# A planned kernel for an 8-core decoder trunk: an order of its own for each engine, banks by planned time, a new beginning and new planned durations

## What was changed

- VectorE, ScalarE and GpSimd each go through the steps sorted by the time at which the plan starts them on that engine; TensorE and SyncE keep the order of the list. `fit` puts a step into the first gap of an engine that is long enough (on ScalarE only where the function tables that are loaded there do), instead of behind everything laid so far. Eight kinds of steps are fences that nothing passes.
- The free PSUM banks are sorted by the planned time of their release, and a step that takes banks is planned no sooner than that.
- At the beginning the first block of x is loaded before all else, in eight pieces of 256 KB; the weights of the first layer wait for it, and most of them for the second block. All loads and stores of x have an event for each piece. Mixer A starts on a block once h of that block is there, not of all five.
- The reciprocal root of the norm stays in its PSUM bank and VectorE reads it there, instead of in an SBUF tile.
- The durations of nearly all steps, the hop between engines and the price of a table load are other numbers.

The diff, cut:

```diff
--- before.py
+++ after.py
...
-    "nsq": "A.6", "nmm": "P.23", "nfin": "A1.25 V5.9", "lora": "P1.85 A.9 V.85", "lorb": "A.6 V.4",
-    "p1": "P.6", "pt": "A1.4", "p2": "G2.1", "p3": "V1.75", "p4": "A1.25", "p5": "G.2",
-    "k0": "P1.85", "k1": "A.9|V.1", "kx": "V.75", "k2": "A.72", "ks": "P.25", "k3": "A1.25", "k4": "V.75",
...
+    "nsq": "A.64", "nmm": "P.3", "nfin": "A1.12 V4.7", "lora": "P1.8 A.8 V.82", "lorb": "A.65 V.5",
+    "p1": "P.32", "pt": "A1.32", "p2": "G2.3", "p3": "V1.3", "p4": "A1.15", "p5": "G.41",
+    "k0": "P1.8", "k1": "A.85|V.1", "kx": "V.75", "k2": "A.72", "ks": "P.3", "k3": "A1.15", "k4": "V.75",
...
-HOP = 0.2
-SWITCH = 1.28
+HOPS = dict(P=0.2, A=0.13, V=0.15, G=0.15)
+DRAIN = 0.0
+BANKT = 0.01
+FENCES = ("init", "even", "wopen", "evenout", "oddload", "evenload", "odd", "finish")
+SWITCH = 1.41
 LOAD = 14.0
+FIRST, ARRIVE = 5.0, 1.2
...
+        self.busy = {x: [] for x in "AVG"}
+        self.floor = dict.fromkeys("AVG", 0.0)
+        self.ended = 0.0
...
-        return len(self.open_banks) >= n
+        if len(self.open_banks) < n:
+            return False
+        if BANKT:
+            self.open_banks.sort(key=lambda b: self.left.get(b, 0.0))
+            self.since = max(self.since, self.left.get(self.open_banks[n - 1], 0.0) - BANKT)
+        return True
...
-        self.left.update((b[0], max(self.at["A"], self.at["V"])) for b in banks)
+        self.left.update((b[0], self.ended) for b in banks)
...
     def step(self, k, since=0.0, small=False, **kw):
 
         work = sum(w for way in WAYS.get(k, ()) for x, w in way if x == "P") * (0.3 if small else 1)
         if work:
-            self.keep(since + HOP)
-            at = max(since + HOP, self.at["P"])
+            self.keep(since + HOPS["P"])
+            at = max(since + HOPS["P"], self.at["P"])
             self.array.append((at, at + work, SHARE.get(k, 0.92)))
         kw["k"] = k
         kw["i"] = len(self.steps)
         self.steps.append(kw)
         ends = [since]
+        kw["at"] = {}
         for way in WAYS.get(k, ()):
             t = since
             for x, w in way:
-                t = max(t + HOP, self.at[x]) + (0.3 * w if small else w)
-                if x == "A" and SETS.get(k, self.tables) != self.tables:
-                    self.tables = SETS[k]
-                    t += SWITCH
-                self.at[x] = t
+                w = 0.3 * w if small else w
+                if x == "P":
+                    start = max(t + HOPS[x], self.at[x])
+                    self.at[x] = start + w
+                    t = self.at[x] + DRAIN
+                else:
+                    start, t = self.fit(x, t + HOPS[x], w, SETS.get(k) if x == "A" else None)
+                kw["at"].setdefault(x, start)
             ends.append(t)
         t = max(ends)
-        kw["t"] = t
+        for x in "AVG":
+            if x not in kw["at"]:
+                kw["at"][x] = max(self.floor[x], since, self.called)
+        if k in FENCES:
+            for x in "AVG":
+                end = max([kw["at"][x]] + [b for a, b, f in self.busy[x]])
+                kw["at"][x] = self.floor[x] = end
+        kw["t"] = self.ended = t
         return kw
+
+    def fit(self, x, t, w, funcs):
+
+        spans = self.busy[x]
+        t = max(t, self.floor[x])
+        had = self.tables if not spans else spans[0][2]
+        for j, (a, b, f) in enumerate(spans):
+            if a - t >= w and (funcs is None or funcs == had):
+                spans.insert(j, (t, t + w, had))
+                return t, t + w
+            t, had = max(t, b), f
+        if funcs is not None and funcs != had:
+            had = funcs
+            w += SWITCH
+        spans.append((t, t + w, had))
+        self.tables = had if x == "A" else self.tables
+        self.at[x] = t + w
+        del spans[:-40]
+        return t, t + w
...
+def ordered(steps, x):
+
+    return sorted(steps, key=lambda s: s["at"][x])
...
-            yield from until(P, lambda: P.at["P"] >= LOAD * (tb + 1) if first else P.did("oadd", L - 1, tb, k))
+            yield from until(P, lambda: P.at["P"] >= FIRST + ARRIVE * (8 * tb + k) if first else P.did("oadd", L - 1, tb, k))
...
-    st = P.step("nfin", P.since, tb == NTB - 1, L=L, tb=tb, ps=bank, g1=P.turn("g1"))
+    st = P.step("nfin", P.since, tb == NTB - 1, L=L, tb=tb, ps=bank)
...
-            yield from until(P, lambda: P.has(L, ("a", g)) and P.did("hT", L, NTB - 1), lambda: P.lock is None and P.claims == 0)
+            yield from until(P, lambda: P.has(L, ("a", g)) and P.did("hT", L, tb) and P.did("even", L),
+                             lambda: P.lock is None and P.claims == 0)
...
+    begin = ["lora", ("a", 0), ("b", 0), ("b", 1), ("a", 1), "z", ("b", 2), ("b", 3), ("a", 2), ("a", 3), ("out", 0), ("out", 1)]
     odd = ["v", ("c", 0), ("c", 1), ("uz", 0), ("uz", 1), ("out", 0), ("out", 1)]
-    for tb in range(2):
-        P.step("xload", L=-1, tb=tb)
+    P.step("xload", L=-1, tb=1)
     P.step("evenload", L=0)
     for L in range(4):
-        P.want(L, *(even if L % 2 == 0 else odd))
+        P.want(L, *(begin if L == 0 else even if L % 2 == 0 else odd))
...
-            act.wait_ge(("ps",) + s["ps"], prior(s["g1"]))
-            rstd = M.g1[:, 0:n]
-            chain("act_norm", ("rstd", i),
-                  (rstd, M.ps[s["ps"][0]][:, 0:n], dict(func=AF.Ln, scale=1.0 / D, bias=1e-6), [over(s["ps"])]),
+            act.wait_ge(("ps",) + s["ps"])
+            rstd = M.ps[s["ps"][0]][:, 0:n]
+            chain("act_norm", ("rstd", i), (rstd, rstd, dict(func=AF.Ln, scale=1.0 / D, bias=1e-6), []),
                   (rstd, rstd, dict(func=AF.Exp, scale=-0.5), []))
...
-                stt(out=x[:, k, 0:n] if L == 4 else M.hT[:, k, span(tb)], in0=x[:, k, 0:n], scalar=w, in1=M.g1[:, 0:n],
+                dve.wait_ge(("xn", L - 1, tb, k) if L else ("xl", -1, tb, k))
+                stt(out=x[:, k, 0:n] if L == 4 else M.hT[:, k, span(tb)], in0=x[:, k, 0:n], scalar=w, in1=M.ps[s["ps"][0]][:, 0:n],
                     op0=ALU.mult, op1=ALU.mult).then_inc(
                         *B.on("dve_norm", ("yo", tb, k) if L == 4 else None, ("hT", L, tb) if k == 7 else None,
-                              over(s["g1"]) if k == 7 else None))
+                              over(s["ps"]) if k == 7 else None, ("hTk", L, tb, k)))
...
+            if L == 0:
+                pool.wait_ge({"lora": None, ("a", 0): ("xl", -1, 0, 7)}.get(s["run"], ("xl", -1, 1, 7)))
...
+            for k in range(8):
+                e.dma_start(out=M.xb[0][:, k, :], in_=M.xT_d[:, k, span(0)]).then_inc(*B.landed("in_x0%d" % k, ("xl", -1, 0, k)))
...
-            if tb >= 2:
-                sp.wait_ge(("hT", L + 1, tb - 2), ("xs", L, tb - 2) if L >= 0 else None)
-            elif L >= 0:
-                sp.wait_ge(*[("hT", L, t) for t in (3, 4)], *[("xs", L - 1, t) for t in (3, 4) if L], *[over(x) for x in s.get("free", [])])
-            if L >= 1:
-                sp.wait_ge(("xs", L - 1, tb))
-            e.dma_start(out=M.xb[tb % 2][:, :, 0:n], in_=(M.xT_d if L < 1 else M.xd)[:, :, span(tb)]).then_inc(
-                *B.landed("in_x%d" % (tb % 2), ("xl", L, tb)))
+            if tb < 2 and L >= 0:
+                sp.wait_ge(*[("hT", L, t) for t in (3, 4)], *[("xs", L - 1, t, k) for t in (3, 4) for k in range(8) if L],
+                           *[over(x) for x in s.get("free", [])])
+            for k in range(8):
+                if tb >= 2:
+                    sp.wait_ge(("hTk", L + 1, tb - 2, k), ("xs", L, tb - 2, k) if L >= 0 else None)
+                if L >= 1:
+                    sp.wait_ge(("xs", L - 1, tb, k))
+                e.dma_start(out=M.xb[tb % 2][:, k, 0:n], in_=(M.xT_d if L < 1 else M.xd)[:, k, span(tb)]).then_inc(
+                    *B.landed("in_x%d%d" % (tb % 2, k), ("xl", L, tb, k)))
...
-    act_program(M, B, steps, Lane(B, nc.scalar, "act"))
-    dve_program(M, B, steps, Lane(B, nc.vector, "dve"))
-    pool_program(M, B, steps, Lane(B, nc.gpsimd, "pool"))
+    act_program(M, B, ordered(steps, "A"), Lane(B, nc.scalar, "act"))
+    dve_program(M, B, ordered(steps, "V"), Lane(B, nc.vector, "dve"))
+    pool_program(M, B, ordered(steps, "G"), Lane(B, nc.gpsimd, "pool"))
...
```

More of the change, by code:

```diff
@@ L419, in keep @@
             return
-        self.steps.append(dict(k="keep", i=len(self.steps), n=n, ps=bank))
+        self.steps.append(dict(k="keep", i=len(self.steps), n=n, ps=bank, at=dict.fromkeys("AVG", at)))
         self.at["P"] += n * KEEP
@@ L578, in gen_lora @@
     P.step("even", L=L)
+    P.past["even", L] = P.since
     for tb in range(NTB):
@@ L1424, in act_program @@
             n = TBS[tb][1]
-            act.wait_ge(prior(s["b"]), ("xl", -1, tb) if s["first"] else ("xn", L - 1, tb, k))
+            act.wait_ge(prior(s["b"]), ("xl", -1, tb, k) if s["first"] else ("xn", L - 1, tb, k))
             A(out=M.b[k % 2][:, 0:n], in_=M.xb[tb % 2][:, k, 0:n], func=AF.Square).then_inc(*B.on("act_norm", ("sq",) + s["b"]))
@@ L1439, in act_program @@
```

(20 more changed lines are left out.)

## What the kernel has to compute

```python
def rmsnorm(x, g):
    return x * rsqrt(mean(x * x, axis=-1) + 1e-6) * g

for layer in range(4):
    h = rmsnorm(x, norm_w[layer])
    proj = h @ w_in[layer]                  # D_MODEL = 1024 -> columns of all branches
    if layer % 2 == 0:
        # A: gated convolution of width 3 over 512 channels
        y_a = a_b * short_conv(a_c * a_h) * silu(a_z)
        # B: RWKV-7, 8 heads x 64: S = S * w_t + (S @ -kk_t) (kk_t * a_t)' + v_t k_t';  y_t = S @ r_t
        y_b = (groupnorm(y) + bonus) * silu(b_z)
    else:
        # C: causal pooling, windows 2/4/8/16, then a 128 x 128 matrix for each group
        y_c = (pooled @ pool_w) * pool_scale * silu(c_z)
        # D: a masked 128 x 128 spatial matrix over chunks of 128 rows
        y_d = u * (w_s @ layernorm(v) + spatial_b) * silu(d_z)
    x = x + concat(y_1, y_2) @ w_out[layer]
y = rmsnorm(x, final_norm_w)
```

## Where the time went without the edit

| | |
|---|---|
| median of 3 runs | 2444.55 us (2432.45 to 2496.69) |
| the profiled execution | 2431.46 us, span 2430.3 us on the slowest core |
| PE busy | 1970.9 us, 81% |
| DVE, ACT, POOL busy | 1353.1 us (56%), 1266.9 us (52%), 370.2 us (15%) |
| filler matmuls (line 1109) | 162.2 us of PE's busy time |
| chain that ended last | PE 55%, ACT 17%, DVE 13%, issue 11%, DMA 4% |
| granted TensorE clock, mean of a core | 0.877 to 0.891 |
| moved by DMA | 135.83 MB, mean 56 GB/s |

### Its profile

How to read it: one execution, slowest core, us unless ns; L and a number is a source line. 1 busy time by engine, 2 the same in 40 slices (tenths; PEclk the granted TensorE clock), 3 DMA queues, 4 the chain that set the end, 5 groups by cost and what they waited for, 6 DMA issues and landing times.

```text
span 2430.3 us, 63456 instructions; the slowest of 8 cores (2416.3 to 2430.3 us)
## 1 busy us (share of the span) xinstructions
PE 1970.9 (81%) x23399; PEld 1164.8 (48%) x23399; DVE 1353.1 (56%) x2669; ACT 1266.9 (52%) x2603; POOL 370.2 (15%) x474
## 2 busy tenths in 40 slices
PE   2687787787888798889988878778877878888897
PEld 1344554555454554444434455455544545444443
DVE  1366565555655545655555556554555664475665
ACT  2566565655656545552254655556465665466323
POOL 0022122122222200000001222221322221000000
PEclk9898898888898799988797779888889989999998
DMA  7111000210101244512252010011100022452305
GB/s 172 44 19 19 2 2 6 51 36 28 19 3 19 37 148 148 143 38 39 71 172 52 2 20 2 2 34 40 36 10 19 3 41 89 149 153 75 61 14 214
DMA packets 63936, 135.83 MB, mean 56 GB/s; under 512 B 6928, under 2 KB 18448, under 8 KB 60048
## 3 DMA queue, kind: packets, MB, share of 16 engines
q1 hardware_dynamic: 57584, 94.79, 11.8%
q0 software_dynamic: 6048, 36.98, 8.8%
HBM read 126.69 MB, written 42.04 MB: 69 GB/s over the span
## 4 chain that ended last, share of the span: by engine, by line
PE 55%; ACT 17%; DVE 13%; issue 11%; DMA 4%; ACTq 0%; DVEq 0%; POOL 0%; SPq 0%; POOLq 0%
PE p L1087 34%; ACT L1389 3%; ACT work L1415 3%; DVE hT L1696 3%; PE p L1109 3%; PE p L1346 2%; PE p L1181 2%; PE py L1109 2%; PE p L1192 2%; DMA work<-xT 1%; PE p L1318 1%; ACT work L1509 1%; DMA work<-xd 1%; ACT work L1405 1%; ACT work L1426 1%
## 5 line engine op out<-in xcount | busy, mean ns | idle before, releaser
L1087 PE MATMUL p<-hT,ws 128*128 128x512 bf16 (+2 forms) x4176 | 882.3, 371 | 91.3 <-DVE work L1666 16.2
L1087 PEld LDWEIGHTS p<-hT,ws 128*128 128x128 bf16 x4176 | 397.1, 106 | 493.9 <-issue 268.8
L1389 ACT ACT_TABLE_LOAD x201 | 257.9, 1283 | 4.7 <-PEq L2210 1.1
L1426 ACT ACTIVATE work<-work 128x512 bf16<-128x512 f32 (+1 forms) x200 | 105.4, 560 | 154.3 <-DVE work L1705 66.1
L1109 PE MATMUL p<-cb 128*128 128x128 bf16 x1987 | 162.2, 244 | 14.4 <-DMA cb<-consts 9.1
L1087 PE MATMUL p<-yTa,ws 128*128 128x512 bf16 (+1 forms) x640 | 148.9, 357 | 16.4 <-DVE work L1705 10.0
L1109 PEld LDWEIGHTS p<-cb 128*128 128x128 bf16 x1987 | 142.6, 111 | 31.1 <-issue 21.5
L2092 POOL TENSOR_TENSOR Hp<-Hsum,eend 128x128 f32<-128x128 f32 x128 | 64.8, 506 | 580.2 <-DVE Hsum L1827 573.9
L1405 ACT ACTIVATE work<-p,prm 128x512 f32<-128x512 f32 (+1 forms) x130 | 81.6, 628 | 135.4 <-PE p L1087 102.1
L1087 PE MATMUL p<-yTb,ws 128*128 128x512 bf16 (+1 forms) x640 | 148.8, 357 | 0.0
L1705 DVE TENSOR_TENSOR work<-work,p 128x512 f32<-128x512 f32 (+1 forms) x160 | 92.8, 604 | 85.7 <-PE p L1087 58.0
(11 more groups left out here) (189 smaller groups left out, 3676.9 us busy)
## 6 DMA issues: line engine op xcount, KB each, us to landing
xd<-work SPq DMA_DIRECT2D x96, 256.0 KB, 2.4
work<-xd SPq DMA_DIRECT2D x12, 2048.0 KB, 10.5
work<-xT SPq DMA_DIRECT2D x8, 2048.0 KB, 10.8
ws<-w_even POOLq DMA_DIRECT2D x14, 1024.0 KB, 9.6
ws<-w_odd POOLq DMA_DIRECT2D x14, 1024.0 KB, 9.1
yT<-work SPq DMA_DIRECT2D x32, 256.0 KB, 2.1
ws<-w_even POOLq DMA_DIRECT2D x8, 768.0 KB, 7.7
Hs<-swkv SPq DMA_DIRECT2D x8, 512.0 KB, 3.6
```

What stands on the lines that cost most here:

```text
L1087: ins = mm(M.ps[ps[0]][:, cols], lhsT=M.WS[slot[0]][:, w0 + k * 128:w0 + (k + 1) * 128], rhs=src(k, sl), start=k == 0, stop=k == 7)
L1389: e.add_instruction(mybir.InstLoadActFuncSet(name=M.nc.get_next_instruction_name(), engine=mybir.EngineType.Activation, act_func_set_id=fu ...
L1426: A(out=M.b[k % 2][:, 0:n], in_=M.xb[tb % 2][:, k, 0:n], func=AF.Square).then_inc(*B.on("act_norm", ("sq",) + s["b"]))
```

## Timing with the edit

The kernel now needs 7.2% less time.

The changed kernel takes 0.928 of the time of the kernel before (95% interval 0.923 to 0.933): it is faster by 7.2%.

The account below looks back on a forecast made before the run. TensorE was taken to bound the kernel, not tightly, with DMA bounding the beginning. 2,445 us less 35 (beginning) and 40 (idle time) gave 2,370 us, with 2,305 to 2,430 us in 8 of 10 cases.

Parts of the forecast that it names:

- a tenth of the 356 us of TensorE's idle time: After 304 us: ScalarE and VectorE steps no longer stand behind later-ready ones, returning about 40 us of 356 us idle.
- The beginning: 35 us forecast: Start of the kernel: earlier h of block 0 saves 27 us, mixer A's earlier start 8 us, about 35 us in all.
- h of block 0 at 22 us instead of 49: Beginning: block in at about 15 us, another 7 us for ScalarE and VectorE steps; 27 us saved, all on the path.
- 8 us from mixer A's earlier start: Beginning: mixer A may start on each block as it comes; counted as only 8 us, since weights land later.
- the way to the slow side: Planned order holds steps back and table sets alternate more: gain at the beginning eaten up, about 2,470 us; slower by over 2%: 0.06.
- One half of it: In-order queues: a filled gap whose input comes late holds back the step behind it; no separate size given.
- The other half: ScalarE: if the two table sets alternate 40 times more, at 1.28 us a load, it loses 51 us.
- VectorE reading the reciprocal root from PSUM: Norm on VectorE: reading the reciprocal root from PSUM should cost nothing that shows.

## Afterwards

### Why the prediction was wrong

The forecast was 2,370 us, 75 us faster, with a range down to 2,305; the kernel came to 2,252 us, some 180 us faster. The direction was right, the size was less than half, and the largest cause was not in the sum. Two steps failed above all: the bank rule had no term, and TensorE's busy time was held fixed.

**The main cause is the bank rule: a step that takes PSUM banks is laid no sooner than the plan has them free, so other matmuls go ahead of it on TensorE.** With that rule taken out of the changed kernel alone (banks first in, first out, no wait), it took 2,334 instead of 2,252 us: 82 us, against 22 us for the engines' own order, 26 us for the new durations and 28 us for the beginning, each put back alone. The rule has two halves: a step waits for the planned release of its banks, and the bank that is planned free first is taken. In kernels without the own order, the rule out was 2,378 us, the waiting alone 2,290, the choice of bank alone 2,364, both 2,274: the waiting gives 88 of 104 us. TensorE keeps the order of the list. Where the plan lays a matmul for which no bank is free yet, everything behind it stands still in reality, and the plan's clock has run ahead. The waits show this in part: with the rule out, the small matmuls of the matrix state stood 25.1 us for ScalarE operations that fill none of their operands but read PSUM banks (11 waits, the longest 3.6 us), and 0 us with it; all idle gaps of TensorE over 2 us together were 68 us longer. The filler matmuls do not explain it, as the 104 us came with only 33 more of them. The prediction described the bank choice in no term at all; it had read the change as one of the vector engines' order.

**The idle time was sized wrongly.** The forecast had a tenth of the 356 us of TensorE's idle time come back, about 40 us, because no ScalarE or VectorE step stands behind one that becomes ready later. The mechanism exists, but alone it is worth 22 us (2,274 us without it), and the idle time after 304 us fell by 71 us, from 356 to 285. What went are long stalls: gaps of TensorE over 2 us fell from 228 to 112 us, shorter ones rose from 216 to 234. A uniform share of the idle time was the wrong way to size it.

**The clock was missing.** The sum held TensorE's busy time fixed. For the same matmuls it fell by 86 us, from 1,971 to 1,885, nearly as much again as the idle time that went (95 us): the mean projection matmul took 351 instead of 371 ns, and the granted clock rose from 0.88 to 0.92 on the cores shown. A part of this is a stretch at 0.81 of full speed that the kernel before does not always have (see "What stays open"). The other part seen is time at 1.2 GHz, which fell from 494 to 349 us. With the bank rule out of the changed kernel it was 431 us (gaps over 2 us: 180 us), with own order and bank rule out 453 us (203 us); the kernel before stood at 494 us (228 us), the changed one at 349 us (112 us). The section on HAM oscillation of the page "TensorE: Matmul & The Clock Gate" in the Trainium skill says that idle stretches of TensorE drop its clock and that the matmuls after them start cold. These four traces agree: the two numbers go up together. Long gaps are not all of it, though: with the old durations alone put back they summed to 108 us, less than in the changed kernel, and the time at 1.2 GHz was 392 us.

**The beginning: 35 us forecast, 28 us measured, by another split.** Forecast was h of block 0 at 22 us instead of 49, 27 us, and 8 us from mixer A's earlier start. h came at 41.3 us, 9 us earlier than before (50.0 us to the end of its last piece). The x block was in at about 20 us instead of 15, while constants, a first piece of weights and the second block were also on the DMA; the reciprocal root was ready at 22.5 us; then VectorE's norm stood from there until 36 us behind a step that waited for a 104 KB state table, issued at 17.6 us behind 16 pieces of x and landed at 34.7 us. The rest of the 28 us is most likely matmuls of mixer A moved forward: from 61 to 122 us TensorE was busy for 49.3 us instead of 37.0. The Trainium skill says on the same page, under "Architectural detail", that ScalarE and VectorE are strict first in, first out; for VectorE the trace agrees, with 14.1 us idle ahead of a step that the norm did not need.

**The durations had no term and were worth 26 us**, but not independently. Without own order and new durations together the kernel took 2,352 us, 100 us more than with both, where the two single losses sum to 48. The likely reading, not tried further: gap filling makes up for wrong durations, and right durations leave little for it to fill.

**Right:** the way to the slow side did not come about. One half of it was there in small: a step whose input came late did hold back the norm behind it, as just told. The other half was not: the table sets alternated less, 189 loads for 201. (That forecast's own sum, 2,445 less 35 plus 51, is 2,461 us and not 2,470.) And VectorE reading the reciprocal root from PSUM cost nothing (743 ns at the median for 747).

**What stays open.** The four single losses sum to 158 of 181 us, but as the parts do not add, this sum proves little. Part of the 181 us is the stretch at 0.81 of full speed (last section). In the profiled execution of the kernel before six cores had it in the second layer, which took 291 us on the slowest core, and two had it elsewhere and did the same layer in 270 us: 21 us for this stretch, and the slowest core had a second one in the third layer. In later runs, beside the experiments, seven executions of the same kernel took 2,405 to 2,415 us with every core at a clock of 0.895 to 0.907. Against these the changed kernel gains 153 to 163 us. So by these numbers some 20 to 30 us of the 181 (an estimate) are not the change's own; whether the change makes that stretch rarer was not tried. Two parts of the change stood in all changed kernels and were never put back alone: the event for each piece of x in all layers, and the reciprocal root left in PSUM.

### What to carry to other kernels

When a plan lays out an in-order engine, buffers belong in its clock as much as operands: a step whose PSUM bank is not planned free must not be laid yet, whatever its inputs say, and that wait was worth more here than reordering the consumers. Look at the long stalls of TensorE rather than at its idle share, and leave a term for the slow clock behind them: here the busy time of the same matmuls fell nearly as much as the idle time. After moving the first data forward, check what else stands ahead of it in the queue of the engine that finishes the first product.

### What the runs showed of the hardware

The clock of the kernel before fell with TensorE at its busiest. In its second layer, from 1090 to 1170 us, where TensorE had no idle time at all, the granted clock was 0.81 (the stretch, its us, busy us and instructions of PE, its weight loads, DVE, ACT and POOL, then granted clock, DMA share and GB/s):

```profile
1090.00:1170.00 80.00, 80.00 (x372) 36.44 (x370) 45.87 (x85) 17.95 (x40) 1.84 (x4) 0.81 0.16 30
```

and its projection matmuls took 391 ns (busy us, mean ns, idle before):

```profile
L1087 PE MATMUL p<-hT,ws 128*128 128x512 bf16 (+1 forms) x359 | 79.7, 391 | 0.0
```

The changed kernel in the same layer, 960 to 1040 us, nearly as busy:

```profile
960.00:1040.00 80.00, 76.22 (x416) 36.67 (x414) 54.27 (x106) 39.06 (x82) 2.36 (x5) 1.00 0.31 72
```

with

```profile
L1136 PE MATMUL p<-hT,ws 128*128 128x512 bf16 (+1 forms) x356 | 68.5, 350 | 1.6 <-DVE yTb L1991 1.1 <-ACT work L1656 0.5
```

The core shown of the kernel before had 275 us at 0.81 (272 us on one other core, 146 us on the six others), the changed kernel none on any core. The Trainium skill, page "TensorE: Matmul & The Clock Gate", in the part on the clock gate, names a limit of 13/16 of the clock for a whole die under dense matmuls on three cores or more. The level agrees with 0.81, but the changed kernel is nearly as dense in its stretch on all eight cores (75.7 to 76.2 of 80 us busy) and stayed at 1.00 on each, so density alone does not decide it here. Nor does the program: two cores of the kernel before (0 and 1) ran their own 1090 to 1170 us at 0.96 and were at 0.81 between 2208 and 2368 us instead.
